# Expert values of two units as dense products over the whole v table

## The diff under test

- Units 7 and 8 gather no value rows. For each of them a table of weights is made, 16,384 experts by 128 rows, in the buffers that have become free: for one row at a time, ScalarE marks each expert's place inside its block of 128 (Abs, then Relu of 1 - x), VectorE makes the product of "block number equals" and the weight, TensorE multiplies the two (128x128x128), and ScalarE copies four rows' results to the table. A group is four rows; 32 groups make a table.
- Unit 7's table is filled during stage 8, unit 8's at the start of stage 9. Then, in stage 9, the v table is read once, in order, in 128 pieces of 512 KB through 5 slots by SP's queue, and each piece is multiplied with both tables (4 products of 128x128 by 128x512).
- Unit 6's value rows are summed in two parts: 12 of 32 steps in stage 7, 20 in stage 8.
- u's ring in units 8 and 9 has 5 and 4 slots in place of 8. Several semaphores are shared to make room for new ones.

```diff
-U_RINGS = [4] + [5] * 7 + [8] * 2
+U_RINGS = [4] + [5] * 8 + [4]
-ALONE = UNITS - 3
+ALONE = UNITS - 1
+SHARED = (UNITS - 3, UNITS - 2)
+DRAWN = UNITS - 4
+DRAWN_FIRST = 12
+CHUNK_SLOTS = 5
...
+        tables = [[A[:, 14368:14368 + 128 * 128]], [A[:, 4096:4096 + 128 * 80], A[:, 35616:35616 + 128 * 48]]]
+        chunk_slot = [A[:, 33568:34592], A[:, 34592:35616], xt[PT], xt[0], G_mix]
+        Y_shared = [P[:, 6:8, :], P[:, 0:2, :]]
...
+            for c in range(NKEYS):                                  # SP
+                slot, last = c % CHUNK_SLOTS, UNITS - 1
+                if c >= CHUNK_SLOTS:
+                    sp.wait_ge(sem("chunks_summed"), c - CHUNK_SLOTS + 1)
...
+                load(chunk_slot[slot], a["uv1"].rearrange("(c p) (x n) -> c x p n", p=128, x=2)[c, 1], f"chunk{slot}_loaded")
...
+            def fill_table(x):                                      # TensorE
+                pe.wait_ge(sem("scores_copied"), UNITS)
+                for g in range(32 * x, 32 * x + 32):
+                    pe.wait_ge(sem("rows_marked"), g + 1)
+                    pe.wait_ge(sem("blocks_weighed"), g + 1)
+                    if g >= 2:
+                        pe.wait_ge(sem("table_copied"), g - 1)
+                    for q in range(4):
+                        at = slice(128 * q, 128 * q + 128)
+                        ins = pe.matmul(P[:, 2 + g % 2, at], marks[g % 2][:, at], blocks[g % 4][:, at], start=True, stop=True, skip_group_check=True)
+                    ins.then_inc(sem("picks_spread"), 1)
+                    yield
+
+            def sum_chunks():
+                pe.wait_ge(sem("table_copied"), 64)
...
+                for c in range(NKEYS):
+                    slot = c % CHUNK_SLOTS
+                    pe.wait_ge(sem(f"chunk{slot}_loaded"), 16 * (c // CHUNK_SLOTS + 1))
+                    for x in range(2):
+                        table = tables[x][0][:, c, :] if c < tables[x][0].shape[1] else tables[x][1][:, c - tables[x][0].shape[1], :]
+                        for b in range(2):
+                            ins = pe.matmul(Y_shared[x][:, b, :], table, chunk_slot[slot][:, 512 * b:512 * b + 512],
+                                            start=(c == 0), stop=(c == NKEYS - 1), skip_group_check=True)
+                    ins.then_inc(sem("chunks_summed"), 1)
...
+                if stage == UNITS - 1:                              # TensorE, stage 9
+                    for _ in fill_table(1):
+                        pass
+                    sum_chunks()
...
+            def mark_rows(g):                                       # ScalarE
...
+                for q in range(4):
+                    ins = act.activation(marks[g % 2][:, 128 * q:128 * q + 128], numbers, ACT.Abs, scale=1.0, bias=row_of[x][:, 4 * turn + q:4 * turn + q + 1])
+                step(ins)
+                act.activation(marks[g % 2], marks[g % 2], ACT.Relu, scale=-1.0, bias=one).then_inc(sem("rows_marked"), 1)
+
+            def copy_table(g):
...
+                for part in tables[x]:
+                    ins = act.copy(part[:, :, 4 * turn:4 * turn + 4], src[:, lo:lo + part.shape[1], :])
...
+            def weigh_blocks(x):                                    # VectorE
+                for n in range(128):
...
+                    ins = dve.tensor_scalar(blocks[g % 4][:, 128 * q:128 * q + 128], numbers, block_of[x][:, n:n + 1], weightT[:, n:n + 1],
+                                            ALU.is_equal, ALU.mult)
...
+                        if stage == UNITS - 2 and e >= 40:          # VectorE, after each dot
+                            pull(blocks_of_unit, 2)
+                        elif stage == UNITS - 1 and e >= 4:
+                            pull(blocks_of_unit, 4)
...
+                if u == UNITS - 1 and i < V_SLOTS:                  # GpSimd, values of unit 9
+                    pool.wait_ge(sem("chunks_summed"), C * (i + 1))
```

More of the change, by code:

```diff
@@ L120, in matrix @@
             return A[:, at:at + c * n].rearrange("p (c n) -> p c n", c=c)
-        u_slot = [A[:, at:at + D] for at in (0, D, 2 * D, 3 * D, 33568, 22560, 23584, 24608)]
+        u_slot = [A[:, at:at + D] for at in (0, D, 2 * D, 3 * D, 33568)]
         v_slot = [A[:, D * b:D * (b + 1)] for b in range(4, 4 + V_SLOTS)]
-        spread = A[:, 12288:14368]
-        spread_at = A[:, 12288:14336].rearrange("p (i x) -> p i x", x=STRIDE)
+        spreads = [A[:, at:at + 2080] for at in (12288, 30752)]
         w_pq = matrix(14368, D, C)
@@ L164, in build @@
         placed_row = P[:, 4:6, :].rearrange("p b n -> p (b n)")
+        tables = [[A[:, 14368:14368 + 128 * 128]], [A[:, 4096:4096 + 128 * 80], A[:, 35616:35616 + 128 * 48]]]
+        tables = [[part.rearrange("p (a n) -> p a n", n=128) for part in parts] for parts in tables]
+        marks = [A[:, at:at + 512] for at in (30752, 31264)]
+        blocks = [x for x in (A[:, 31776:32288], A[:, 32288:32800], G[:, 0:512], G[:, 512:1024])]
+        block_of, row_of = ([A[:, at:at + 128] for at in ats] for ats in ((32832, 33088), (32960, 33216)))
+        chunk_slot = [A[:, 33568:34592], A[:, 34592:35616], xt[PT], xt[0], G_mix]
+        Y_shared = [P[:, 6:8, :], P[:, 0:2, :]]
+        numbers, drawn_weightT = rows_r[:, 128:256], rows_r[:, 256:384]
+        sixteens, one = rows_r[:, 384:384 + TOPK], rows_r[:, 400:401]
         ada_w = [A[:, at:at + 4096].rearrange("p (q n) -> p q n", q=4) for at in (25920, 39712, 35616, 22560, 26656)]
@@ L332, in added_at, with pieces_spread, spread_of, weightT_of @@
         def added_at(u, rows=0):
-            return sum(ROWS[ORDER[i % TILES]] // together(i) for i in range(u)) + (rows // together(u) if rows else 0)
+            return sum(ROWS[ORDER[i % TILES]] // together(i) for i in range(u) if i not in SHARED) + (rows // together(u) if rows else 0)
         def v_at(u):
-            return sum(ROWS[ORDER[i % TILES]] for i in range(u))
+            return sum(ROWS[ORDER[i % TILES]] for i in range(u) if i not in SHARED)
+        def pieces_spread(u):
+            return 4 * sum(i not in SHARED for i in range(u))
+        def spread_of(u):
+            return spreads[u == UNITS - 1]
+        def weightT_of(u):
+            return drawn_weightT if u == DRAWN else weightT
+        def values_of(stage):
+            if stage == DRAWN + 1:
+                return DRAWN, 0, DRAWN_FIRST
+            if stage == DRAWN + 2:
+                return DRAWN, DRAWN_FIRST, STRIDE
+            if stage - 1 in SHARED:
+                return stage - 1, 0, 0
+            return stage - 1, 0, STRIDE
         def row_slot(u, i):
@@ L623, in _, with store_result @@
             gate_row(G_ffn, "ffn1", 0, "ffn_gate_loaded")
-            for k, t in enumerate(ORDER):
+            def store_result(k):
+                t = ORDER[k]
                 sp.wait_ge(sem("experts_added"), unit(1, k) + 1)
                 load(o["y_p"][rows_of(t), :] if t < PT else o["y_s"], xt[t][0:ROWS[t], :], "y_stored")
-            sp.wait_ge(sem("y_stored"), 16 * TILES)
-            sp.wait_ge(sem("kept_past_stored"), 32)
+            sp.wait_ge(sem("y_stored"), 32)
+            store_result(0)
+            for c in range(NKEYS):
+                slot, last = c % CHUNK_SLOTS, UNITS - 1
+                if c >= CHUNK_SLOTS:
+                    sp.wait_ge(sem("chunks_summed"), c - CHUNK_SLOTS + 1)
+                elif slot == 0:
+                    sp.wait_ge(sem("dots_done"), u_at(last))
+                elif slot == 1:
+                    sp.wait_ge(sem("row_placed"), last - PLACED + 1)
+                    sp.wait_ge(sem("dots_done"), u_at(last) + 4)
+                elif slot == 2:
+                    sp.wait_ge(sem("y_stored"), 32 + 16)
+                elif slot == 3:
+                    store_result(1)
+                    sp.wait_ge(sem("y_stored"), 32 + 16 * 2)
+                else:
+                    sp.wait_ge(sem("picks_spread"), 64)
+                load(chunk_slot[slot], a["uv1"].rearrange("(c p) (x n) -> c x p n", p=128, x=2)[c, 1], f"chunk{slot}_loaded")
+            for k in range(2, TILES):
+                store_result(k)
+            sp.wait_ge(sem("y_stored"), 32 + 16 * TILES)
         @block.tensor
@@ L846, in attention @@
                 if layer == 1:
-                    for name in ("bkT_copied", "bqT_copied", "bv_copied"):
-                        pe.wait_ge(sem(name), k + 1)
+                    pe.wait_ge(sem("bT_copied"), 2 * k + 2)
+                    pe.wait_ge(sem("bv_copied"), k + 1)
                 for i in range(HEADS + 3):
@@ L1065, in _ @@
                     continue
[L1066 to L1070, removed]
+                if stage == UNITS - 1:
+                    pe.wait_ge(sem("table_copied"), 32)
+                turn_weights(*place(stage - 1))
+                if stage == UNITS - 1:
+                    for _ in fill_table(1):
+                        pass
+                    sum_chunks()
+                else:
+                    u, lo, hi = values_of(stage)
```

(157 more changed lines are left out.)

66 lines of the change are left out of this document (34 added, 32 removed).

## The computation

```python
def one_block(xb):                                  # 128 rows of 1024
    q = (xb @ w_q).reshape(PEER_BLOCK, P_HEADS, 2, P_HALF)
    s = jnp.einsum('nhpe,hpke->nhpk', q, subkeys, preferred_element_type=jnp.float32)
    top_s, top_i = lax.top_k(s, P_TOPK)
    ...
    g = jax.nn.softmax(best_s, axis=-1).astype(xb.dtype)
    ue = u[idx]                                     # (128, 8, 16, 1024)
    ve = v[idx]
    a = jax.nn.gelu(jnp.einsum('nd,nhkd->nhk', xb, ue))
    return jnp.einsum('nhk,nhkd->nd', g * a, ve)
```

## Baseline

| | before |
|---|---|
| time, median of 3 runs | 3905.94 us (3904.91 to 3911.99) |
| profiled execution, its own time | 3900.49 us |
| span of that execution | 3898.7 us |
| moved by DMA | 1475.82 MB, mean 379 GB/s |
| PE busy | 2607.2 us (67%) |
| DVE busy | 2331.2 us (60%) |
| ACT busy | 526.9 us (14%) |
| POOL busy | 2257.9 us (58%) |
| granted TensorE clock, mean | 0.819 |

### One profiled run, no edit

One profiled execution on the slowest core, in us unless ns is written; L12 is line 12 of the kernel. 1 busy time (PEld: TensorE's weight loads), 2 busy tenths in 40 slices (PEclk: granted clock), 3 DMA queues, 4 the chain that ended last, 5 costly groups with the idle time before them and its releaser, 6 DMA issues.

```text
span 3898.7 us, 31780 instructions
## 1 busy us (share of the span) xinstructions
PE 2607.2 (67%) x9649; PEld 957.1 (25%) x9649; DVE 2331.2 (60%) x5876; ACT 526.9 (14%) x1288; POOL 2257.9 (58%) x2374
## 2 busy tenths in 40 slices
PE   6878673765555465757456676766757787777799
PEld 2344350331222111212122232222213221111122
DVE  1237688795776457655763566786567567744410
ACT  2234420111110101120111012011102100000000
POOL 1111436657666656665666566556665677777766
PEclk8889886887777785678667778877877899999999
DMA  8945989999999999999999999999999999999999
GB/s 333 328 153 167 314 257 325 383 339 402 403 402 403 415 416 395 398 410 412 406 404 359 407 400 412 403 402 393 414 414 412 390 415 415 415 415 415 415 406 374
DMA packets 482008, 1475.82 MB, mean 379 GB/s; under 512 B 59008, under 2 KB 135344, under 8 KB 481168
## 3 DMA queue, kind: packets, MB, share of 16 engines
q0 software_dynamic: 347792, 1268.25, 82.6%
q1 hardware_dynamic: 108464, 193.49, 13.4%
q10 hardware_dynamic: 25584, 12.06, 1.1%
HBM read 1448.97 MB, written 26.21 MB: 378 GB/s over the span
## 4 chain that ended last, share of the span: by engine, by line
DMA 41%; PE 17%; POOL 17%; DVE 13%; issue 9%; ACT 1%; SPq 1%; ACTq 0%; DVEq 0%; POOLq 0%
DMA A<-in_uv,A 38%; POOL A L2068 9%; POOL A L2088 9%; PE P L1008 8%; DVE A L1889 6%; PE P L950 1%; PE P L726 1%; PE P L916 1%; DMA A<-kBp_scratch 1%; PE P L663 1%; PE P L745 1%; DMA qB_scratch<-A 1%; SPq L399 1%; PE P L878 1%; DVE A L1775 1%
## 5 line engine op out<-in xcount | busy, mean ns | idle before, releaser
L1008 PE MATMUL P<-A 128*32 128x512 f32 x4608 | 1318.5, 812 | 982.7 <-DMA A<-in_uv,A 962.0
L1889 DVE CUSTOM_DVE_ANT_0 A<-P,A 128x1024 f32<-128x1024 f32 x1052 | 1281.3, 1223 | 996.2 <-DMA A<-in_uv,A 987.4
L2068 POOL DMA_INDIRECT A<-in_uv,A x1152 | 1114.9, 968 | 725.1 <-DVE A L1889 483.8
L2088 POOL DMA_INDIRECT A<-in_uv,A x1152 | 1097.4, 953 | 556.6 <-issue 301.0
L1008 PEld LDWEIGHTS P<-A 128*32 128x32 f32 x4608 | 269.0, 132 | 1832.2 <-issue 1414.8
L1027 PE MATMUL P<-A 128*128 128x512 f32 (+1 forms) x480 | 230.5, 620 | 22.8 <-DMA A<-in_w_kv 15.6
L878 PE MATMUL P<-A 128*128 128x128 f32 (+2 forms) x832 | 155.1, 322 | 70.1 <-DVE A L1738 69.3
L916 PE MATMUL P<-A 128*128 128x512 f32 (+1 forms) x320 | 160.0, 637 | 12.3 <-DMA A<-in_w_oB 7.5
L865 PE MATMUL P<-A 96*64 96x320 f32 (+9 forms) x320 | 147.9, 558 | 28.0 <-DMA A<-kBp_scratch 14.6
L892 PE MATMUL P<-A 128*64 128x128 f32 (+2 forms) x832 | 138.0, 303 | 33.8 <-ACT A L1371 33.7
L878 PEld LDWEIGHTS P<-A 128*128 128x128 f32 (+2 forms) x832 | 123.3, 216 | 138.2 <-DVE A L1738 88.1
(11 more groups left out here) (190 smaller groups left out, 2175.5 us busy)
## 6 DMA issues: line engine op xcount, KB each, us to landing
A<-in_ada_w POOLq DMA_DIRECT2D x28, 2048.0 KB, 9.9
A<-in_w_kv SPq DMA_DIRECT2D x80, 512.0 KB, 8.7
A<-in_uv,A POOLq DMA_INDIRECT x2304, 10.0
A<-in_w_oA SPq DMA_DIRECT2D x40, 512.0 KB, 6.8
A<-in_w_q SPq DMA_DIRECT2D x40, 512.0 KB, 8.0
A<-in_w_oB SPq DMA_DIRECT2D x40, 512.0 KB, 9.8
A<-in_p_w_q SPq DMA_DIRECT2D x2, 4096.0 KB, 15.8
A<-in_p_w_q SPq DMA_DIRECT2D x8, 512.0 KB, 5.0
```

The source lines that it names most:

```text
L1008: ins = pe.matmul(Y[32 * j:32 * j + 32, b, :], spread[:, w:w + STRIDE], row[:, 512 * b:512 * b + 512], start=(m == 0), stop=(m == STRIDE - ...
L1889: dve.tensor_tensor_reduce(u_slot[b], row, u_slot[b], 1.0, 0.0, ALU.mult, ALU.add, dots[u % 2][:, j:j + 1]).then_inc(sem("dots_done"), 1)
L2068: pool.indirect_dma_start(u_slot[b], None, table, bass.IndirectOffsetOnAxis(ap=expert[u % 2][:, j:j + 1], axis=0)).then_inc(sem(u_gathered ...
L2088: pool.indirect_dma_start(row, None, table, bass.IndirectOffsetOnAxis(ap=expertT[u % 3][:, n:n + 1], axis=0)).then_inc(sem(name), 16)
```

## Timing with the edit

The kernel now needs 2.1% more time.

The changed kernel takes 3990.19 us (median of 8 runs, 3983.66 to 3995.91) against 3908.28 us for the kernel before in the same runs: a ratio of 1.0207, 95% interval 1.0194 to 1.022. It is slower by 2.1%; a gain of 2.4% had been forecast.

What follows compares the result with a forecast made beforehand. The prediction took transfers to bound the kernel in stages 6 to 9. Its terms, 98 + 46 - 64 + 12 = 92 us saved, took 3905.9 to about 3814 us, with 3768 to 3872 in 8 cases of 10.

Steps and rivals of the forecast that it cites:

- the 512 dense products need 134.6/288 = 0.467 us each: In stage 9, the dense products were to take 239 us of TensorE, less than their transfers.
- its own sum: Savings over stages 7 to 10: 98 + 46 - 64 + 12 = 92 us saved.
- Stage 9 until the end of the sums: Stage 9, with table filling and dense sums, was to take 390 us in place of 326.
- 300 us for stage 7: Stage 7, with 48 value gathers instead of 128, was to move 122 MB in 300 us, 98 saved.
- 283 for stage 8: Stage 8, keeping 208 of 256 gathers, was to take 283 us: transfers 267 us, DVE the limit.
- some 100 us with the start: Start of stage 9: filling unit 8's half of the table, 32 groups at near 3 us each on ScalarE.
- About half of the transfer rate: During the table filling in stage 9, about half the transfer rate lies idle, costing 50 to 60 us.
- The last stage: Stage 10 prefetches a few rows and was to take 160 instead of 172 us.
- The way to slower that was named: Serial table filling at 5 us a group, stage 8 330 us, stage 9 500, kernel 3955 us; slower overall 0.09.
- VectorE as the limit: In stage 8, 128 block products at 338 ns add 43 us to DVE's 223, making it the limit.

## Afterwards

### Why the prediction was wrong

**The main cause.** The change is slower because the 512 dense float32 products take 442 us of TensorE in one stage, where the transfers beside them need only 293 us and so can't hide them. In the trace each float32 product of 128x128 by 128x512 is two instructions, 0.432 us apart: 1024 instructions in 442.43 us, in an unbroken chain, with no wait for a transfer. With half of the products left out the kernel took 3848.67 us instead of 3990.19; with the products on the upper 16 bits of the same numbers (512 instructions, coarser sums) 3833.43, and that is 1.9% faster than the kernel before. With all but five of the table's transfers left out it took 3994.54, and the products again 442 us.

**The step that failed.** The forecast took "the 512 dense products need 134.6/288 = 0.467 us each, 239 us, less than their transfers" and so left stage 9 to the transfers. The 134.6 us and the count of 288 belong to the projections of the selection, whose source in the kernel before is

```python
                    for b in range(2):
                        for c in range(C):                          # C = 8
                            ins = pe.matmul(P[:, b, :], hT[:, c, :], w_pq[:, c, 512 * b:512 * b + 512], start=(c == 0), stop=(c == C - 1))
```

These are 16 products a unit, for 9 units (unit 0 has a loop of its own): 144 products, so 288 counts instructions, two a product. One product cost 134.6/144 = 0.935 us there, and 512 of them about 479 us, well above their transfers. One multiplication of counts in the source would have turned the forecast round: with 100 us of filling and 479 of products in place of 390, its own sum is 98 + 46 - 253 + 12 = 97 us lost, about 4003 us. Stage 9 until the end of the sums was put at 390 us and took 92.6 + 442.4 = 535, 145 us more, of the 176 us by which the whole forecast was off.

The Trainium skill, page "FP8 and Floating Point Precision", section "TensorE Precision Notes", says that true FP32 makes 4 passes through the array. The traces agree: 0.432 us at the full granted clock of 2.4 GHz are 1037 cycles for 512 columns, about two a column in each of the two instructions, four a column in all, and with the products on the upper 16 bits one instruction followed the other about 0.23 us apart at that clock, about one cycle a column.

**What the change did to TensorE's work.** The kernel before has this line for the sums of gathered values, on the page's costliest groups (count, busy, mean of one, idle before):

```profile
L1008 PE MATMUL P<-A 128*32 128x512 f32 x4608 | 1318.5, 812 | 982.7 <-DMA A<-in_uv,A 962.0
```

L1008 sums the gathered values of 1152 rows, so 4 instructions a row and 512 for a unit of 128 rows: as many as a unit's dense sum needs, 128 pieces x 2 halves x 2. The dense form saved no TensorE work, it moved it. Before, these 512 were spread over a stage of 329 or 326 us, under the transfers (PE was busy with them for 233 and 241 us); now two units' worth stands in one stretch that may only begin after the second table is filled, and behind which unit 9's values wait. Of the 442 us, transfers would have needed 293 (the length of that stretch with the products on the upper 16 bits): 150 us were lost to PE.

**The terms that held.** The lengths of stages 7 and 8 came nearly as forecast: 300 us for stage 7, measured 308.1; 283 for stage 8, measured 293.0. The table of unit 8 was put at "some 100 us with the start", and took 92.6; its steps follow ScalarE (7 operations a group, 79.4 us busy in all), one group in about 2.46 us. About half of the transfer rate was to lie idle meanwhile; 264 GB/s were moved, of the 415 of stage 9 before. The last stage was put at 160 and took 169.0. The four terms together:

| | forecast, us | measured, us |
|---|---|---|
| stage 7 | 300 | 308.1 |
| stage 8 | 283 | 293.0 |
| stage 9, until the sums end | 390 | 535.0 |
| values of unit 9 | 160 | 169.0 |

Together they are 1133 us forecast and 1305.1 measured: 172 of the 176 us.

**The way to slower that was named** was another: table filling at 5 us a group, with stage 8 at 330 us. Filling kept to 2.46 us a group and stage 8 was shortened. That the 500 us it gave stage 9, and the 3955 us in all, came near the measured 535 and 3990 was luck.

**What stays open.** Why stage 8 took 10 us more than forecast was not tried. The forecast had VectorE as the limit, with 128 block products of 338 ns, 43 us. They took 38.7 us, VectorE was busy 251 of 293 us, and it waited 29 us for rows, so it was not full. DMA moved 373 GB/s there against 408 before, and GpSimd waited 46 us for dots to free u slots, of which there are 5 in place of 8. Whether the shorter ring or the turns of dots and block products on VectorE set the pace is not shown.

### What to carry to other kernels

When a row of one line prices another line, divide by the number of operations that the source makes, not by the count of instructions: a float32 product stood as two instructions here, and with that count the loss of 2% could have been forecast in place of a gain of 2%. Saving bytes in a transfer-bound stretch is worth what the next engine leaves: list each engine's total for the new stage, not only the transfers, and ask whether work that used to be spread under two stages now stands in one. With half of the products left out and the transfers as they are, the kernel went from 2.1% slower to 1.4% faster than before.

### What the runs showed of the hardware that was not expected

With half of the products left out, the two streams of transfers beside the sums shared the rate evenly, though one is gathers issued by GpSimd (4 slots) and the other plain loads issued by SP (5 slots). The chain of that run passes a piece in the same slot every 12.6 us, one turn of five pieces: 2.5 us a piece of 0.524 MB, 208 GB/s, half of the 407 GB/s that this stretch moved in all. In its 222.6 us 89 pieces were multiplied and 87 dots made, each from a gather of the same size.

The granted clock differed from stretch to stretch. In stage 8, with fewer value sums (PE busy 129 of 293 us, before 252 of 329), its mean was 0.70, against 0.98 before, and while the table was filled it was 0.61, though PE was busy for 64 of 93 us. In the stretch of sums beside unit 9's dots it was 0.99 with float32 products, and 0.65 with those on the upper halves of the same numbers:

```profile
3372.30:3594.90 222.60, 177.02 (x356) 61.81 (x356) 106.91 (x174) 0.00 (x0) 85.87 (x91) 0.99 1.02 407
```

```profile
3370.30:3593.20 222.90, 146.48 (x356) 35.24 (x356) 107.19 (x174) 0.00 (x0) 85.92 (x91) 0.65 1.02 410
```

The first row is the run with half of the products left out, the second the one on the upper halves; both have four instructions a piece, and both wait for transfers (DMA share 1.02). The mean of 0.65 is made of both levels: the same four products took 1.89 us where the clock was 0.50 (1.2 GHz), and 1.08 us where it was 1.00 (2.4 GHz). The lower level cost the second run nothing here, since its pace was that of the pieces: the two stretches are 222.6 and 222.9 us long.
